# The attention's probabilities turned by DMA transposes instead of by TensorE and ScalarE

**Profiler page.** One profiled execution on the slowest core, in us unless ns is written; L12 is line 12 of the kernel. 1 busy time (PEld: TensorE's weight loads), 2 busy tenths in 40 slices (PEclk: granted clock), 3 DMA queues, 4 the chain that ended last, 5 costly groups with the idle time before them and its releaser, 6 DMA issues.

```text
span 2919.2 us, 53811 instructions; the slowest of 8 cores (2898.7 to 2919.2 us)
## 1 busy us (share of the span) xinstructions
PE 2747.8 (94%) x18176; PEld 1447.5 (50%) x18176; DVE 1622.0 (56%) x3936; ACT 989.1 (34%) x2742; POOL 151.3 (5%) x286
## 2 busy tenths in 40 slices
PE   2899999998999999999899999999999999999998
PEld 2654444443446555555444655555444544444443
DVE  1135655555773365565667445655567435555567
ACT  1123334443432333334433233343333233333320
POOL 0000000000000000000000000000000000000000
PEclk7899999999999999999999999999999999999999
DMA  6243333325333433433353344444353444444442
GB/s 169 75 71 56 61 63 52 66 52 117 116 132 93 80 66 55 67 66 64 57 168 132 91 83 73 71 69 72 66 160 127 97 83 80 73 74 79 93 140 105
DMA packets 60379, 256.21 MB, mean 88 GB/s; under 512 B 6992, under 2 KB 12560, under 8 KB 47616
## 3 DMA queue, kind: packets, MB, share of 16 engines
q0 software_dynamic: 43680, 145.18, 29.3%
q1 hardware_dynamic: 14976, 101.10, 9.6%
q10 hardware_dynamic: 1456, 6.49, 0.8%
HBM read 356.19 MB, written 45.78 MB: 138 GB/s over the span
## 4 chain that ended last, share of the span: by engine, by line
PE 80%; DVE 9%; DMA 4%; issue 3%; ACT 3%; DVEq 0%; ACTq 0%; POOL 0%; POOLq 0%
PE ps L450 51%; PE ps L561 17%; PE ps L677 3%; PE ps L494 2%; PE ps L507 2%; PE ps L523 2%; DMA sb_bufB<-xin 1%; DVE sb_scr L1058 1%; DVE sb_scr L1062 1%; ACT sb_scr L802 1%; PE ps L473 1%; DMA sb_bufA<-ck 1%; DMA sb_bufB<-ck 1%; PE ps L584 1%; ACT sb_Sp L731 1%
## 5 line engine op out<-in xcount | busy, mean ns | idle before, releaser
L450 PE MATMUL ps<-sb_bufA,sb_wbuf 128*128 128x512 bf16 (+5 forms) x4864 | 915.5, 345 | 12.3 <-DVE sb_bufB L1040 12.1
L450 PE MATMUL ps<-sb_bufB,sb_wbuf 128*128 128x512 bf16 (+5 forms) x4864 | 843.8, 328 | 20.2 <-DVE sb_bufA L1040 20.2
L450 PEld LDWEIGHTS ps<-sb_bufA,sb_wbuf 128*128 128x128 bf16 x4864 | 432.8, 98 | 445.1 <-issue 22.6
L450 PEld LDWEIGHTS ps<-sb_bufB,sb_wbuf 128*128 128x128 bf16 x4864 | 408.7, 98 | 418.4 <-issue 34.5
L731 ACT ACTIVATE sb_Sp<-sb_Sp,sb_negm 128x257 f32<-128x257 f32 x608 | 305.3, 504 | 676.4 <-DVE sb_negm L917 676.4
L912 DVE SCALAR_TENSOR_TENSOR sb_Sp<-sb_dm,ps 128x256 f32<-128x256 bf16 x608 | 226.8, 414 | 56.6 <-PE ps L494 56.0
L561 PE MATMUL ps<-sb_wres,sb_bufB 128*128 128x512 bf16 (+1 forms) x1056 | 250.5, 388 | 6.7 <-DVE sb_bufB L1097 4.2
L739 ACT COPY sb_PTsb<-ps 128x512 bf16<-128x512 bf16 x304 | 176.5, 581 | 212.2 <-PE ps L507 207.8
L1114 POOL DMA_DIRECT2D sb_wbuf<-win x208 | 110.1, 530 | 2473.4 <-PE ps L450 1657.4
L561 PE MATMUL ps<-sb_wres,sb_bufA 128*128 128x512 bf16 (+1 forms) x960 | 228.6, 389 | 6.9 <-ACT sb_bufB L860 6.9
L917 DVE TENSOR_REDUCE sb_negm<-sb_Sp 128x2 f32<-128x514 f32 x304 | 209.2, 688 | 42.3 <-ACT sb_Sp L727 13.2
(11 more groups left out here) (157 smaller groups left out, 2272.8 us busy)
## 6 DMA issues: line engine op xcount, KB each, us to landing
sb_wbuf<-win POOLq DMA_DIRECT2D x208, 512.0 KB, 5.2
sb_wres<-wout POOLq DMA_DIRECT2D x48, 512.0 KB, 7.7
xres<-sb_bufA SPq DMA_DIRECT2D x20, 1024.0 KB, 3.9
sb_bufB<-xres SPq DMA_DIRECT2D x18, 1024.0 KB, 5.5
sb_bufA<-xin SPq DMA_DIRECT2D x11, 1024.0 KB, 4.9
xres<-sb_bufB SPq DMA_DIRECT2D x10, 1024.0 KB, 3.9
sb_bufA<-xres SPq DMA_DIRECT2D x9, 1024.0 KB, 5.6
y<-sb_bufB SPq DMA_DIRECT2D x8, 1024.0 KB, 3.9
```

Source lines behind the costliest of these rows:

```text
L450: ins = h.matmul(ps[bank][:, 0:n], lhsT=w[:, kc, :], rhs=hcols(l, kc, s, n), start=(kc == 0), stop=(kc == 15))
```

**Timings so far.**

| | before |
|---|---|
| median of 3 runs | 2918.57 us (2916.69 to 2921.92) |
| profiled execution: its time / its span on the slowest core | 2920.75 us / 2919.2 us |
| granted TensorE clock, mean of the slowest core | 0.977 |
| TensorE matmul busy | 2747.8 us (94%) |
| VectorE / ScalarE busy | 1622.0 us (56%) / 989.1 us (34%) |
| layer 0's mixed stage, 200 to 660 us: TensorE / VectorE / ScalarE busy of 460 us | 455.19 / 269.79 / 185.48 us |
| the same stretch: mean busy share of the 16 DMA engines | 0.34 |
| DMA moved by the core | 256.21 MB |

**Reference program.**

```python
def sink_attention(q, k, v, dist, mask, sinks):
    s = jnp.einsum('...qkgd,...skd->...kgqs', q, k, preferred_element_type=jnp.float32) * scale
    s = jnp.where(mask, s - slopes * dist.astype(jnp.float32), NEG_INF)
    m = jnp.maximum(s.max(-1, keepdims=True), sink)
    p = jnp.exp(s - m)
    denom = p.sum(-1, keepdims=True) + jnp.exp(sink - m)
    p = (p / denom).astype(v.dtype)
    return jnp.einsum('...kgqs,...skd->...qkgd', p, v)

# in each layer
q, k, v, g_a, b_g, u, g_c = split_projection(xp, w_in[l])
o_att = prompt_window_attention(q, k, v, sinks[l])        # blocks of 128 queries against 256 keys
cy, c_state = causal_conv(u, conv_w[l], ...)
xp = combine(xp, o_att, b_g * cy, g_a, g_c, w_out[l], ln_g[l], ln_b[l])
```

**Patch.** The T items of TensorE and ScalarE go. SP's queue walks `ORDER` and issues a DMA transpose of each `Pb` (128 x 512, bfloat16, 128 KB) straight into `PTsb`, which has three buffers in turn, with a semaphore for each. SP's stores of the key and value windows move into the same walk, at the places of the KS and VS items. VectorE, before it overwrites a `Pb`, waits for the landing of the transpose of two steps earlier, where it waited for TensorE's transposes; PV waits for the landing, where it waited for ScalarE's copy.

```diff
-        PTsbf = [sb("PTsb%d" % i, [128, 512], BF16) for i in range(2)]
+        PTsbf = [sb("PTsb%d" % i, [128, 512], BF16) for i in range(3)]
...
-                    elif kind == "T":                       # TensorE
-                        _, c, bi, i = item
-                        gs = steps0 + i
-                        e.wait_ge("const_dve", 2)
-                        e.wait_ge("p_done", 2 * gs + 2)
-                        e.wait_ge("pt_sbuf", gs)
-                        e.wait_ge("s_pt", 8 * l)
-                        for ee in range(2):
-                            for sc in range(2):
-                                ins = h.transpose(out=ps6h[:, (ee * 2 + sc) * 128:(ee * 2 + sc + 1) * 128],
-                                                  in_=Pb[i % 2][:, ee, sc * 128:(sc + 1) * 128], identity=identb[:, :])
-                        ins.then_inc(sems["pt_psum"], 1)
...
-                        e.wait_ge("pt_sbuf", gs + 1)        # TensorE, PV
+                        e.wait_ge("pt_dma%d" % (gs % 3), 16 * (gs // 3 + 1))
...
-                                               rhs=PTsb[r][:, ee, sc, :], start=(sc == 0), stop=(sc == 1))
+                                               rhs=PTsb[gs % 3][:, ee, sc, :], start=(sc == 0), stop=(sc == 1))
...
-                    elif kind == "T":                       # ScalarE
-                        _, c, bi, i = item
-                        gs = steps0 + i
-                        e.wait_ge("pt_psum", gs + 1)
-                        e.wait_ge("pv_done", gs - 1 if i >= 2 else steps0)
-                        h.copy(out=PTsb[i % 2][:, :, :, :],
-                               in_=ps6h[:, 0:512].rearrange("p (e s q) -> p e s q", e=2, s=2)).then_inc(sems["pt_sbuf"], 1)
...
-                    e.wait_ge("pt_psum", gs - 1 if gs >= 2 else 0)      # VectorE, normalise
+                    if gs >= 2:
+                        e.wait_ge("pt_dma%d" % ((gs - 2) % 3), 16 * ((gs - 2) // 3 + 1))
...
+                for item in ORDER[l]:                       # SP's queue
+                    if item[0] == "T":
+                        _, c, bi, i = item
+                        gs = first_step(l) + i
+                        e.wait_ge("p_done", 2 * gs + 2)
+                        e.wait_ge("pv_done", gs - 2 if gs >= 3 else 0)
+                        h.dma_start_transpose(out=PTsbf[gs % 3][:, :].rearrange("p (b q) -> p b q", b=4),
+                                              in_=Pb[i % 2][:, :, :].rearrange("p e s -> p (e s)")).then_inc(
+                                                  sems["pt_dma%d" % (gs % 3)], 16)
+                    elif item[:2] == ("KS", 1):
...
+                    elif item[0] == "VS" and item == [o for o in ORDER[l] if o[0] == "VS"][-1]:
...
```

More of the change, by code:

```diff
@@ L274 @@
      "state_dma", "v_new", "qs_done", "conv_dve", "conv_act", "conv_smp", "conv_mixed", "ucol_done",
-     "scores", "sink_col", "biased", "neg_max", "exp_done", "recip", "p_done", "pt_psum", "pt_sbuf", "pv_done",
+     "scores", "sink_col", "biased", "neg_max", "exp_done", "recip", "p_done", "pv_done",
      "gated",
@@ L281 @@
     + ["w_dma%d" % i for i in range(3)] + ["x_dma%d" % i for i in range(5)]
-    + ["zr_out%d" % i for i in range(2)] + ["x_in%d" % i for i in range(3)] + ["x_out%d" % i for i in range(3)])
+    + ["zr_out%d" % i for i in range(2)] + ["pt_dma%d" % i for i in range(3)] + ["x_in%d" % i for i in range(3)] + ["x_out%d" % i for i in range(3)])
 def build_program():
@@ L593, in _ @@
                         e.wait_ge("sk_dma", 16 * (l + 1))
-                        e.wait_ge("pt_sbuf", first_step(l + 1))
+                        e.wait_ge("pv_done", first_step(l + 1))
                         e.wait_ge("s_kT", sg if bb >= 1 else 0)
@@ L1164, in _ @@
                 h.dma_start(out=scst[:, :], in_=scd[l]).then_inc(sems["state_dma"], 16)
[L1165 to L1176, removed]
+                for item in ORDER[l]:
[8 more added lines that the diff above has]
+                    elif item[:2] == ("KS", 1):
+                        e.wait_ge(*GR.free[GR.at[l, "KS", 1, 0]])
+                        for bb in range(4):
+                            h.dma_start(out=kwsd[l, bb, 124:128, :],
+                                        in_=zr[0][bb * 4:(bb + 1) * 4, 0:256]).then_inc(sems["zr_out0"], 16)
+                        e.wait_ge(*GR.free[GR.at[l, "KT", 1, 0]])
+                        h.dma_start(out=kwpd[l], in_=kvst[:, 0:256]).then_inc(sems["kv_out"], 16)
+                        h.dma_start(out=kwsd[l, :, 0:124, :], in_=ckd[l, :, 4:128, :]).then_inc(sems["cache_out"], 16)
+                        h.dma_start(out=vwsd[l, :, 0:124, :], in_=cvd[l, :, 4:128, :]).then_inc(sems["cache_out"], 16)
+                    elif item[0] == "VS" and item == [o for o in ORDER[l] if o[0] == "VS"][-1]:
+                        e.wait_ge(*GR.free[GR.at[(l,) + [o for o in ORDER[l] if o[0] == "V" and o[1] == NPB - 1][-1]]])
+                        h.dma_start(out=vwpd[l], in_=kvst[:, 256:512]).then_inc(sems["kv_out"], 16)
+                        e.wait_ge(*GR.free[GR.at[(l,) + item]])
+                        for bb in range(4):
+                            h.dma_start(out=vwsd[l, bb, 124:128, :],
+                                        in_=zr[1][bb * 4:(bb + 1) * 4, 0:256]).then_inc(sems["zr_out1"], 16)
```

**Predicted.** The prediction took TensorE to bound the kernel where the change acts; three quarters of its transposes' 117.4 us, some 88 us, would come back, giving 2831 us, with a range of 2795 to 2990 us.

**Outcome.** Faster: a run takes 0.86% less time than it did.

The changed kernel takes 2893.62 us (2892.53 to 2896.02, 4 runs); its ratio to the kernel before is 0.9914, with a 95% interval of 0.9894 to 0.9933. That is faster by 25 us (0.9%), where 88 us had been forecast: the time lies inside the forecast range of 2795 to 2990 us, but the gain is less than a third of the one that the sum gave. Some runs, most of all in the session of the experiments, were disturbed by a lower clock on some cores, and all medians here are of the undisturbed ones. The kernel before took 2915.8 us in that session.

The account below looks back on a forecast made before the run.

Parts of the forecast that it names:

- the sum: Whole kernel: three quarters of the transposes' 117.4 us come back, some 88 us, which gives 2831 us.
- TensorE bounds the mixed stages: Layer 0's mixed stage: TensorE is busy for 455.19 of 460 us, VectorE for 269.79, ScalarE for 185.48.
- The size of the term: TensorE's four transposes of each step: 0.39 us in the timeline, 117.4 us in all, some 88 us coming back.
- The share of these transposes in the chain that ended last: Chain that ended last: it holds only 2% of the span at TensorE's transposes, about 58 us.
- in some steps TensorE will wait for VectorE instead: Some steps, unnamed: TensorE waits for VectorE, a reason why only three quarters of 117.4 us come back.
- its quarter of 117.4 us: TensorE's removed transposes: the part of their 117.4 us not expected back, as three quarters, some 88 us, were.
- Transposes land in 3 to 6 us: The 304 DMA transposes of 128 KB: a landing of 3 to 6 us taken as likeliest, giving 2831 us.
- a landing within 8 us delays nobody: Probabilities' buffer: the tighter bound on a landing is VectorE's next writing of it, 8.0 us after the probabilities were written.
- The feared case: DMA transposes landing only after 12 us: two `Pb` buffers allow 6.3 us a step against 5.2, about 3250 us; slower 0.32.

**Why the prediction was right in its direction and wrong in its size.**

**TensorE bounds the mixed stages (a layer's first scores to its last), so its time there counts: right.** In 237 of 300 steps the interval from one product of probabilities and values (PV) to the next shortened by 0.22 us, just what the missing transposes left free in the rows, and it did so too (243 of 300) when nothing was turned anywhere.

**The size of the term: wrong.** The forecast took the transposes at their busy time, 0.39 us for a step and 117.4 us in all, and let three quarters, 88 us, come back. A busy span is not a price where the spans of neighbours overlap: in the kernel before PV started 0.31 us after the transposes did, and without them PV starts 0.09 us later behind its projection than they had. The price of turning a block on TensorE was 0.22 us, 68 us for 304 steps of 0.223 us. The share of these transposes in the chain that ended last, 2% or about 58 us, was in the forecast's hands and lay nearer. The Trainium skill, "Perfetto Trace Analysis", section "Identifying the Most-Contended Engine", calls the busy share of matmuls a poor measure of how close a kernel is to its roofline, because pipelined instructions look smaller in the trace. The price of one group is another question, and there the trace shows the other direction: these transposes looked larger, 0.39 us for a price of 0.22.

**The main cause of the small gain is these two things: a turn that costs TensorE 0.22 us, not 0.39, and VectorE's chains, which kept most of the 30 us that lie between these 68 and the 38.0 that the mixed stages gained (1843.5 to 1805.5).** For each head pair the taps of the convolution stand ahead of the bias of the scores in VectorE's order, and TensorE's next scores and the projections behind them wait for that. The chain of taps starts at a projection's end, so TensorE's earlier arrival there is only a longer wait: in layer 0, 0.74 us where it had been 0.29. Two runs show that it is this chain and not the DMA. With nothing turned at all, and so no DMA transpose, the mixed stages took 1808.6 us, as long as with them. With the taps and the first gate step cut to 64 columns in both kernels, the change gave 56.0 us in the mixed stages and 46.7 us in all: 18 of the 30 us came back with this edit alone. On the six cores with all matmul records TensorE's waits for VectorE in the mixed stages grew by 19 us and its waits for landings by 3; up to 2.6 us more are stretches at TensorE's lower clock of 1.2 GHz (30.3 us in sum, before 25.2), which after the change start at waits for VectorE, and some 5 us of the 30 stay open. The forecast had foreseen that in some steps TensorE will wait for VectorE instead, and its quarter of 117.4 us, 29 us, is near the 30; but it worked that size out from no row, so the match is luck, and it was taken off a sum that was 49 us too high. That the time lies inside the range is owed to the range's width of 195 us.

**Transposes land in 3 to 6 us, and a landing within 8 us delays nobody: right in the main.** They landed in 4.0 us in the median (2.4 to 10.6, 19 of 304 later than 8 us, on the slowest core), and TensorE waited 5.1 us and VectorE 5.6 us for them in the whole kernel, nearly all of it for landings over 8 us; one PV at the end of a layer waited 0.5 us for a landing of 6.5. The feared case, 12 us for each, did not come in the mixed stages, but it is real next to large loads: with three residual loads of 1 MB put ahead of each layer's last transposes on SP's queue, the two right behind them landed after 17.1 to 21.7 us, and the kernel took 2926.7 us. That is no faster than without the change. The Trainium skill, "Advanced Engine Details and Errata", section "X-Bar Transpose (TRN2)", says that transposing DMAs are as fast as plain ones. The trace does not agree: on SP's queue after the change one kind of plain store of 128 KB landed in 1.8 us in the median, another in 7.4 and all other plain transfers of that size in 2.5 to 3.0 us; the transposes landed in 4.0 us, none in less than 2.4.

**What the forecast left out: what stands behind the transposes in SP's queue.** The residual loads and the constants of the LayerNorm are now issued behind the last transposes. On the slowest cores the loads of layer 1 go out 10.5 us ahead of the last PV, where it was 16.7 us, the constants land 12.6 us behind it, where it was 9.0, and VectorE waits for them. VectorE in layer 1's output stage, after the change (timeline):

```profile
1461.69 0.15 DVE L942 TENSOR_SCALAR sb_rstd<-sb_mv 128x1 f32<-128x1 f32 x1
1465.15 2.74 DVE L946 SCALAR_TENSOR_TENSOR sb_bufB<-sb_bufB,sb_mv,sb_scr 128x512 f32<-128x512 f32 x4 [3.30 <-DMA sb_scr<-lnb]
```

In the kernel before it went on without a wait there:

```profile
1480.28 0.15 DVE L960 TENSOR_SCALAR sb_rstd<-sb_mv 128x1 f32<-128x1 f32 x1
1480.40 2.74 DVE L964 SCALAR_TENSOR_TENSOR sb_bufB<-sb_bufB,sb_mv,sb_scr 128x512 f32<-128x512 f32 x4
```

VectorE's waits for these constants grew from 1.3 to 10.7 us (mean of the 8 cores, four layers added). The last of them took no longer from issue to landing than before (17.9 us in the median, where it was 18.3), so they came later because they were issued later. The output stages (from a layer's last PV on) took 705.4 us in sum, 8.3 us more than before, of which layer 1 has 5.3; with nothing turned and SP's order as before they took 698.1, and the waits for the constants were 1.3 us again.

**The account.** 68 us of TensorE's work, less 30 us given back in the mixed stages, less 8 us in the output stages: 30 us, and the mean span of the 8 cores fell by 32.9 (2909.5 to 2876.6). The slowest core set the time and fell by 25 to 28 us. After the change the slowest core lies 14 us above the mean, where it was 10 before (its granted clock was 0.974, the lowest of the 8; that of the slowest core before was 0.977); why its clock fell more than the others', no run here tells.

**What to carry to other kernels.**

Price an instruction that is to go from a dense stream by the starts of its neighbours with and without it, not by its busy time. Then look on the engine that comes second for the chains that begin at an instruction of the first one: there an earlier arrival is only a longer wait, and a gain per step has to be counted without those steps. And when work moves to another queue, ask what stood in that queue behind it.

**What was not expected of the hardware.**

- The DMA transposes are cheap company in bytes but not in packets. SP's queue went from 14,976 to 180,352 packets and from 9.6% to 18.8% of the 16 engines' span. For 304 transposes that is 544 packets each, and 0.092 x 2890.9 / 304 = 0.87 us of all 16 engines for 128 KB, about 150 GB/s; the plain traffic of the same queue before, 101.10 MB in 9.6% of 2919.2 us, comes to about 360 GB/s. Weight loads landed in 6.0 us, where it was 5.2, and nothing waited longer for that in the mixed stages. Issuing one held SP's queue for 1.19 us.
- A wait can cost more than its own length. With the taps and the first gate step cut, the mixed stages of the kernel before became 73 us shorter, nearly all of it in 41 steps, where TensorE's listed waits for VectorE were 48.8 us. Up to 12.6 us more came from the clock: 25.2 us of these stages had run at 1.2 GHz, and in that run nothing of them did. Some 12 us stay open.
- Missing matmul records change a list of waits. In the kernel before two of the 8 cores lack 261 records each, and their lists put 24 us on VectorE where the other six agree on 48.8.
